# Earlier entry of the second token tile and a re-paced sample stream in a two-layer decoder step

**Profile.** How to read it: one execution, slowest core, us unless ns; L and a number is a source line. 1 busy time by engine, 2 the same in 40 slices (tenths; PEclk the granted TensorE clock), 3 DMA queues, 4 the chain that set the end, 5 groups by cost and what they waited for, 6 DMA issues and landing times.

```text
span 1760.8 us, 28928 instructions; the slowest of 8 cores (1750.1 to 1760.8 us)
## 1 busy us (share of the span) xinstructions
PE 1704.3 (97%) x10964; PEld 824.9 (47%) x10964; DVE 842.7 (48%) x1480; ACT 557.7 (32%) x968; POOL 164.8 (9%) x262
## 2 busy tenths in 40 slices
PE   6899899999999999999999999999999999999997
PEld 2345454444445445444445445444444444444444
DVE  4556566564431432332387775656445124134246
ACT  3655666544111011011212214555431110110144
POOL 2322212011100000000100000111100000000000
PEclk9999999999999999999999999999999999999998
DMA  8984577878464714420630003695947122221013
GB/s 166 232 155 111 114 106 121 136 117 133 60 97 72 108 19 78 72 36 1 107 50 3 1 1 55 93 165 104 151 78 108 26 35 49 37 39 34 1 50 144
DMA packets 108661, 143.59 MB, mean 82 GB/s; under 512 B 7232, under 2 KB 78528, under 8 KB 106960
## 3 DMA queue, kind: packets, MB, share of 16 engines
q0 software_dynamic: 93408, 115.72, 42.2%
q1 hardware_dynamic: 13152, 23.50, 4.4%
q10 hardware_dynamic: 1968, 2.54, 0.4%
HBM read 226.84 MB, written 14.58 MB: 137 GB/s over the span
## 4 chain that ended last, share of the span: by engine, by line
PE 84%; DMA 5%; ACT 4%; DVE 4%; issue 2%; SPq 1%; POOL 0%; DVEq 0%; ACTq 0%; POOLq 0%
PE pb L710 82%; DMA W<-cv 2%; DMA xT<-x_t 1%; PE pb L990 1%; ACT hA L1401 1%; DMA xT<-wk_x 1%; DMA xT<-wv_x 1%; DVE hA L2013 0%; PE pb L1077 0%; DVE hA L2011 0%; PE pb L883 0%; DMA W<-wq_x 0%; ACT L1475 0%; DVE hA L1914 0%; SPq L504 0%
## 5 line engine op out<-in xcount | busy, mean ns | idle before, releaser
L710 PE MATMUL pb<-hA,slots 128*128 128x512 bf16 x3920 | 857.9, 379 | 4.4 <-DVE W L1982 3.7
L710 PEld LDWEIGHTS pb<-hA,slots 128*128 128x128 bf16 x3920 | 380.9, 98 | 460.3 <-issue 9.7
L710 PE MATMUL pb<-W,slots 128*128 128x512 bf16 (+2 forms) x1760 | 364.7, 367 | 0.4 <-DVE W L2245 0.4
L2245 DVE TENSOR_TENSOR W<-W,pb 128x512 bf16<-128x512 f32 x168 | 115.6, 688 | 456.9 <-PE pb L710 428.3
L1673 ACT ACTIVATE W<-pb 128x512 f32<-128x512 f32 x168 | 100.2, 597 | 649.6 <-PE pb L710 649.5
L710 PEld LDWEIGHTS pb<-W,slots 128*128 128x128 bf16 x1760 | 166.7, 98 | 186.3 <-issue 0.6
L2266 DVE TENSOR_TENSOR xT<-xT,pb 128x512 f32<-128x512 f32 x248 | 169.2, 687 | 109.3 <-PE pb L710 109.3
L710 PE MATMUL pb<-slots,hA 128*128 128x512 bf16 x640 | 145.8, 382 | 1.5 <-DVE slots L1943 1.0
L1914 DVE SCALAR_TENSOR_TENSOR hA<-xT,prm,W 128x512 bf16<-128x512 f32 x128 | 87.7, 746 | 53.5 <-ACT W L1417 53.5
L1957 DVE TENSOR_TENSOR xT<-xT,pb 128x512 f32<-128x512 f32 x128 | 83.5, 683 | 44.8 <-PE pb L710 44.7
L710 PEld LDWEIGHTS pb<-slots,hA 128*128 128x128 bf16 x640 | 60.9, 98 | 75.4 <-issue 8.5
(11 more groups left out here) (278 smaller groups left out, 1235.1 us busy)
## 6 DMA issues: line engine op xcount, KB each, us to landing
W<-cv POOLq DMA_DIRECT2D x24, 512.0 KB, 10.0
slots<-w_gate POOLq DMA_DIRECT2D x12, 768.0 KB, 9.8
slots<-w_up POOLq DMA_DIRECT2D x12, 768.0 KB, 14.2
slots<-w_down POOLq DMA_DIRECT2D x6, 1536.0 KB, 22.9
y_t<-xT SPq DMA_DIRECT2D x7, 1024.0 KB, 3.9
W<-ckt POOLq DMA_DIRECT2D x12, 512.0 KB, 17.4
hA<-ckt POOLq DMA_DIRECT2D x12, 512.0 KB, 22.0
slots<-w_in_odd POOLq DMA_DIRECT2D x10, 512.0 KB, 10.2
```

The costliest lines, as they stand in the source:

```text
L710: inst = p.e.matmul(out, lhsT=l, rhs=r, start=start and i == 0, stop=stop and i == n - 1)
L2245: p.e.tensor_tensor(out=act[:, f - g_first(g), t, :], in0=silu_buf(p, l), in1=bk(("u", l, f, t))[:, :], op=ALU.mult).then_inc(*T.tick("v_a ...
```

**Timings so far.**

| | before |
|---|---|
| time, median of 3 runs | 1770.88 us (1770.02 to 1856.83) |
| the profiled execution's own time | 1762.34 us |
| its span, slowest core | 1760.8 us |
| TensorE busy | 1704.3 us (97%) |
| VectorE busy | 842.7 us (48%) |
| ScalarE busy | 557.7 us (32%) |
| TensorE busy in the first 22 us | 5.70 us |
| TensorE busy from 22 to 50 us | 25.31 us |
| TensorE busy from 50 to 100 us | 45.07 us, granted clock 0.93 |
| TensorE busy from 460 to 1090 us | 629.13 us of 630 |

**Computes.**

```python
h = rmsnorm(x, norm_mix[0])                       # mean of squares over 1024 features
p = h @ w_in_even                                 # 1024 -> 1536: a, g, z_B
za = p[..., :512] * sigmoid(p[..., 512:1024]); zb = p[..., 1024:]
ya = silu(layernorm(causal_dwconv(za, w=31)))     # depthwise convolution
yb = multiscale_pool(zb) @ w_grp * scale          # windows 2, 4, 8, 16
x = x + concat([ya, yb]) @ w_out_even
# every layer, with keys and values of 256 memory tokens
x = x + softmax((rmsnorm(x) @ wq) @ k.T / 16) @ v @ wo
x = x + (silu(h @ w_gate) * (h @ w_up)) @ w_down
# the sample does the same, but each of its rows has its own cached k and v (256 x 1024 each)
```

**Patch.** The entry: the first half of the second tile (`xT[1]`, feature chunks 0 to 3) is fetched by the GpSimd queue right behind the weights `Win`, and only chunks 4 to 7 by the SyncE queue, in two parts with semaphores of their own. The first chunk of `Win` waits for two parts of `xT[0]` instead of one, and the other chunks no longer wait for all four. The squares of the second tile are made in four parts, which ScalarE does within the input stage of the first tile: parts 0 and 1 after the third copy of `z`, part 2 between the last sigmoid and the last copy of `z`, part 3 after that. TensorE adds them up part by part.

Two moves in the even layer: the squares `("x0", 0)` go from the fourth tile's input stage to behind the first fold, and the residual add of the second tile goes in between the pools of the third tile's input stage, as the third tile's already was.

The pace of the sample: two steps in every block from the fourth on, where it was 2, 4, then 2 up to the fifteenth, then 3; three instead of two beside each half of the last attention output; and one beside every pair of the first feed-forward part, where it was from the third pair on. Summed over the places, the new pace stands behind the old one by 1 to 5 steps from the fifth block on to the feed-forward.

```diff
 def steps_of(b):
-    return (0, 0, 0, 2, 4)[b] if b < 5 else 2 if b < 15 else 3
+    return 2 if b >= 3 else 0
...
@@ sp_prog
                     put_z4(p, t, half, (0, 1), "d_z4%d")
                     if t == 0 and half == 0:
-                        for k in (0, 4):
-                            e.dma_start(out=xT[1][:, k:k + 4, :], in_=x_t[1, :, k:k + 4, :]).then_inc(*T.land("d_xt1", 0))
+                        for s in (2, 3):
+                            e.dma_start(out=xT[1][:, 2 * s:2 * s + 2, :], in_=x_t[1, :, 2 * s:2 * s + 2, :]).then_inc(*T.land("d_x%d" % s, 1))
...
@@ pool_prog
             p.wait_ge("d_x0", 0)
+            p.wait_ge("d_x1", 0)
             for k in (0, 4):
                 e.dma_start(out=Win[0][:, k:k + 4], in_=win_e[0, :, k:k + 4]).then_inc(*T.land("d_win0" if k else "d_win0a", 0))
-            p.wait_ge("d_x3", 0)
             for c in (1, 2, 3):
                 e.dma_start(out=Win[c], in_=win_e[c]).then_inc(*T.land("d_win%d" % c, 0))
+            e.dma_start(out=xT[1][:, 0:4, :], in_=x_t[1, :, 0:4, :]).then_inc(*T.land("d_xt1", 0))
...
@@ pe_prog
             pe_conv(p, 0, (0, 1))
-            pe_rms(p, "mix0", 1)
+            pe_rms_parts(p, 1)
             pe_pool(p, 0, (3,))
...
+        def pe_rms_parts(p, t):
+
+            b = p.bank(("rms", "mix0", t))
+            for k in range(8):
+                p.wait_ge("a_sq", ("mix0", t, k // 2))
+                i = p.e.matmul(pb[b][:, :], lhsT=ones_rms[:], rhs=hT[t][:, k, :], start=k == 0, stop=k == 7)
+            i.then_inc(*T.tick("m_rms", ("mix0", t)))
...
@@ pe_attn, and the same in dve_attn; in act_attn 6 steps instead of 4 before the pairs
                 next(sample, None)
                 next(sample, None)
+                next(sample, None)
             for i, (f, t) in enumerate(FIRST):
...
                 pe_gu(p, l, f, t)
-                if i >= 2:
-                    next(sample, None)
+                next(sample, None)
...
@@ act_prog
             act_conv(p, 0, (0, 1))
-            act_sq(p, "mix0", 1)
             act_rstd(p, "mix0", 1)
...
             act_fold_g(p, 0, 0)
+            act_sq(p, "x0", 0)
             act_sq(p, "x0", 1)
...
+        def act_sq_part(p, t, s):
+
+            if t and s < 2:
+                p.wait_ge("d_xt1", 0)
+            else:
+                p.wait_ge("d_x%d" % s, t)
+            p.e.activation(out=hT[t][:, 2 * s:2 * s + 2, :], in_=xT[t][:, 2 * s:2 * s + 2, :], func=AF.Square).then_inc(*T.tick("a_sq", ("mix0", t, s)))
...
@@ act_in
                 e.activation(out=tmp0, in_=bk(("ev", t, c, "g"))[:, :], func=AF.Sigmoid).then_inc(*T.tick("a_sig", (t, c), frees=("ev", t, c, "g")))
+                if t == 0 and c == 3:
+                    act_sq_part(p, 1, 2)
...
-                if c == 2 and t == 3:
-                    act_sq(p, "x0", 0)
+                if t == 0 and c >= 2:
+                    for s in ((0, 1), (3,))[c - 2]:
+                        act_sq_part(p, 1, s)
...
@@ dve_prog
             for t in (1, 2):
-                dve_out(p, "m0", t - 1)
+                if t == 1:
+                    dve_out(p, "m0", 0)
...
@@ dve_in
                 dve_pool(p, t, g)
-                if t == 3:
-                    dve_out(p, "m0", 2, ((0, 2), (2, 4), (4, 8))[g - 1])
+                if t >= 2:
+                    dve_out(p, "m0", t - 1, ((0, 2), (2, 4), (4, 8))[g - 1])
```

More of the change, by code:

```diff
@@ L716, in pe_prog @@
             pe_rms(p, "mix0", S)
[L717 to L721, removed]
+            pe_rms_parts(p, 0)
             pe_in(p, 0)
@@ L1297, in act_prog @@
             for s in range(4):
-                p.wait_ge("d_x%d" % s, 0)
-                e.activation(out=hT[0][:, 2 * s:2 * s + 2, :], in_=xT[0][:, 2 * s:2 * s + 2, :], func=AF.Square).then_inc(*T.tick("a_sq", ("mix0", 0, s)))
+                act_sq_part(p, 0, s)
             p.wait_ge("p_const", "rms")
@@ L1610, in act_attn @@
             act_sq(p, ffn, 2)
-            for _ in range(4):
+            for _ in range(6):
                 next(sample, None)
```

**Outcome.** The kernel now needs 0.67% more time.

The changed kernel takes 1782.09 us (median; lowest 1776.35) against 1770.14 us for the kernel before on the same chip. The ratio is 1.0067, with a 95% interval of 1.0053 to 1.0080: slower by about 12 us, where 12 us faster had been forecast. Executions in which one die ran at a clearly lower clock than the other are left out of the ratios.

The account below looks back on a forecast made before the run. With TensorE busy for 97% of the span, only single gaps and the slow clock behind them could be won back: 5.5 + 4.5 + 1 + 3 - 1 = 13 us, from 1770.9 to 1758 us, range 1747 to 1769.

Parts of the forecast that it names:

- The sample's pace: Sample's steps in both layers: later, more even steps ease waits for cached values, though buffers also come free later; 3 us gained.
- The residual add between the pools: Second tile's residual add, moved between the third tile's pools: should remove most of a 1.2 us TensorE wait; 1 us gained.
- The entry: Second tile half fetched early: last square at about 46.5 us, second input projection near 56 instead of 61.7; 5.5 us gained.
- The deduction of 1 us: At the entry, the first weights are asked for some 2 us later: 1 us lost at most.
- The squares moved out of the fourth tile's input stage: Squares of 3.6 us no longer stand before the last sigmoid, ending TensorE's 3.0 us wait and slow clock; 4.5 us gained.
- the prediction's strongest way to the other side: ScalarE waits for second-tile parts, full DMA queues land inputs no sooner, delayed buffers starve value steps: about 1778 us.

**Why the prediction was wrong.**

The changed kernel took 1782.09 us against 1770.14 us for the kernel before (ratio 1.0067), where 1758 us had been forecast from a sum of four terms and one deduction.

**The sample's pace, booked as 3 us gained, cost about 12 us and is the main cause.** The prediction said that later and more even steps ease the waits for the sample's cached values, and counted 3 us gained although buffers also come free later. The measured sign is the other way. The pace alone, put into the kernel before, made 1782.19 us of 1770.63 (ratio 1.0070, 1.0047 to 1.0093), and taken out of the changed kernel it left 1769.12 (ratio 1.0001). TensorE's waits for cached values rose from 3.4 to 11.7 us with the change, mean of the cores.

The mechanism is a ring of three buffers that the reader itself paces. The sample has sixteen value steps in a layer, 0 to 15; each reads one load of 512 KB, and from value 7 on the loads go round three buffers, so that 7, 10 and 13 share one. The last steps are taken beside the pairs of the feed-forward (a gate and an up product, 3.6 us). A value buffer is asked for again only when TensorE has read it. The new pace reads values 7 to 9 in one go behind the last attention output and wants value 10 one pair later, about 7 us after the request. It wants value 13 three pairs on, though its load and the 1 MB of weights for the next unit, asked for ahead of it, need some 19 us. The old pace had read value 10 fourteen microseconds earlier (391.6 against 405.4 us on core 4) and left two pairs without a step, about 7 us in which the ring filled while TensorE worked. Three runs bear this out. With the loads of values 10 to 15 cut to half, the new pace took 1767.28 us. With steps even earlier than in the kernel before but no rest at the pairs, it took 1801.28 us, one wait alone being 11.87 us. With value 13 asked for ahead of the weights, it took 1782.92 us, and the wait went over to the weights (4.0 us). So it is neither lateness nor the order of the queue; what is left is how much must land between the read that frees a buffer and the read that needs it, whether by the length of single loads or by their sum. The loads came in a lump: in the stretch from 380 to 420 us the DMA engines were busy for 0.74 instead of 1.00, as the queue waited for the reads of values 7 to 9, and from 420 to 460 for 0.70 instead of 0.33 (core 4).

**The clock was left out of the bill for this risk.** Between the two traced executions the waits of TensorE grew by 6.9 us only (43.3 to 50.2 us, sums over all causes, mean of the cores), and the mean span by 15.7 us (1755.7 to 1771.4). The mean granted clock fell from 0.9939 to 0.9891, which over 1770 us is an estimated 8.5 us more; the two together are 15.4 us. TensorE's busy time bears the estimate out: 1702.2 us before and 1710.9 after, mean of the six cores with complete records. These two executions lie further apart than most: over seven executions of the changed kernel and nine of the kernel before, the mean span is 1767.7 against 1759.5 us and the mean clock 0.9904 against 0.9929, which by the same estimate is 4.4 us of the 8.2. One pair behind a wait of 3.5 us took 5.31 us against 3.62 for one in full run: its 16 products took 332 ns each against 226, part of them at 1.2 GHz and part at 2.4. This agrees with the Trainium skill, page "TensorE: Matmul & The Clock Gate", section "Part 1: The HAM clock gate", by which an idle array falls to half rate and is released by activity. The prediction had counted the slow clock at the entry and at the moved squares, where it gained, and not where the change could lose.

**The residual add between the pools, booked as 1 us gained, cost about 7 us.** The second tile's residual add was moved in between VectorE's pools of the third tile. It did end a wait of TensorE of 1.2 us, and the first add started 10 us earlier, the last 3 us (mean of the cores). But VectorE works in order: behind the pools and the adds stand the sample's projection and convolution, ScalarE's copy for the sample's layer norm waits for those (`bS`, moved from 161.4 to 166.6 us on core 4), and ScalarE's squares of the fourth tile (3.6 us) stand behind that copy. TensorE then waits 2.6 and 3.2 us, and runs the sum of squares at 446 ns a product. With the add back in its place and the old pace, two executions took 1762.03 and 1758.57 us, against 1769.12 with the old pace alone. The prediction looked at the wait that the move removes and not at what it puts behind eight adds.

**The entry, booked as 5.5 us less 1 us, gave about 3 us.** Half of the second tile was fetched early, by another queue, and its squares were cut into four parts. The sum of squares did close up with the convolution, and the first work on the second tile's `h` started 2.8 us earlier in the changed kernel's trace; over all traces of kernels with this entry it was 2.8 to 4.1 us. What failed is the landing of the late half. The last square was to be done at about 46.5 us; it ended at 46.6 to 52.9, 49.1 as a mean of the cores, and the second input projection started at 58.1 as a mean, where 56 had been forecast (61.3 before). From the request to the start of the last square the late 1 MB took 8.4 to 12.9 us, where the 2 MB of before had taken 11.0 to 14.8 on the cores whose square waited for it: half the bytes saved about 2.5 us. The deduction of 1 us did not show: the first weights were asked for 2.6 us later, and VectorE worked on the first tile at 30 and 40 us as early as before (0.1 us earlier, mean of the cores). The timeline of ScalarE and TensorE on core 4, the slowest here:

```profile
38.91 1.08 SPq L441 DMA_DIRECT2D xT<-x_t  x2
...
48.97 1.06 ACT L1394 ACTIVATE hA<-xT 128x1024 bf16<-128x1024 f32 x1 [4.81 <-DMA xT<-x_t]
49.93 0.58 ACT L1494 ACTIVATE W<-pb 128x512 f32<-128x512 f32 x1
...
51.80 1.06 ACT L1394 ACTIVATE hA<-xT 128x1024 bf16<-128x1024 f32 x1 [1.28 <-DMA xT<-x_t]
...
53.08 1.67 PE L805 MATMUL pb<-hA,ones_rms 128*128 128x512 bf16 x7 [0.16 <-ACT hA L1394]
...
62.00 6.81 PE L888 MATMUL pb<-hA,slots 128*128 128x512 bf16 x23 [2.85 <-DVE hA L1929]
```

The last copy of `z`, on this core at 41.6 before, waits in order behind a square whose data is not there, until 49.9. The DMA engines were busy for 0.98 of the time from 22 to 50 us, against 0.94 before (core 4 in both). Whether the shared DMA time is why the late half took so long was not tested. By the Trainium skill, page "DMA: Bandwidth & Descriptors", section "Queues, rings and completion order", each DMA engine takes turns between the queues that have work for it, which would let the GpSimd queue's copies slow the SyncE queue's tile; no run here separates the two.

**What held.** The squares moved out of the fourth tile's input stage gave 3.4 us, where 4.5 were counted: with the old pace, the distance to the kernel before went from +3.5 us at the fourth tile's start to +0.1 at its residual add, and with the residual add back in its place as well from -3.7 to -7.1. The gentler pace in the early blocks did pay, before the values were due: from the fourth tile's residual add to the last attention tile's first add the changed kernel went from +1.0 to -0.8 us, with the old pace from +0.1 to +1.5. This gain is inside the 12 us that the pace cost in all. And the prediction's strongest way to the other side named the right place, delayed buffers that starve the value steps, with 1778 us, but the range ended at 1769 and left it out. Put together, the pace at -12 us, the add at -7, the squares at +3.4 and the entry at about +3 make about -13 us, against a measured loss of 12.

**What to carry to other kernels.**

Where a reader frees the buffers for its own next loads, spreading its reads evenly is no gain by itself; here it cost 12 us. Work out for each reuse what must land between the read that frees the buffer and the read that needs it, other loads in the queue included, and put the rests where the most bytes are due. When an operation is moved within an engine's program, follow what now stands behind it to the engine that sets the end; here removing a wait of 1.2 us made two of 2.6 and 3.2 us. And a wait of TensorE has a second half, the slow clock behind it, that belongs in the sum of both outcomes.

**What the runs showed that was not expected.**

About half of the loss was clock and not waiting: by the estimate from the granted clock 8.5 us beside 6.9 us of waits in the two traced executions, and 4.4 of 8.2 us over all those compared. The cost also depends on the core: in one execution, the changed kernel's cores had spans from 1760.4 to 1782.4 us, with clocks from 0.994 to 0.986 and waits for cached values from 7.7 to 15.7 us, where the kernel before had 1750.1 to 1760.8 us. The metric is the slowest core, so the spread counts too.
